# Page loads and regrouping in the compression, and where cross attention's row norms are made

## The diff under test

In the compression GpSimd regroups sequences 0 and 1 before it begins any load, and each of its later loads stands one sequence further back in its program; of sequence 2, SyncE loads pages 0 to 6 and GpSimd none. The sums of squares for cross attention's norms of 8 of the 9 tiles are made by ScalarE in the output projection, into a PSUM tile that nothing reads, and their means, roots and reciprocals are made there once for all; the last tile's norm is made in cross attention as before. There VectorE only scales the rows of the other 8.

```diff
@@ compress, sync
-                    ahead.load_pages(sp, q, range(N_SP), s_raw)
+                    ahead.load_pages(sp, q, range(N_SP if q >= RAW else n_pages - 1), s_raw)
@@ compress, gpsimd
                 for q in range(n_seq):
-                    if q == 1:
-                        ahead.load_pages(pool, RAW - 1, range(N_SP, n - 1), ahead.s_raw_pool)
...
                     for k in range(4 if q else 2):
...
                         nc.gpsimd.tensor_copy(pairs[:, q % 2, k], raw[q % RAW][:, k].rearrange("p r c d -> p c r d")
                                               ).then_inc(s_pair, 1)
-                    if q + RAW < DB:
-                        pool.wait_ge(s_pair, paired(q))
-                        if q == 0:
-                            pool.wait_ge(s_first, 2)
-                        ahead.load_pages(pool, q + RAW, range(N_SP, n - 1), ahead.s_raw_pool)
+                    if 1 <= q and q - 1 + RAW < DB:
+                        pool.wait_ge(s_pair, paired(q - 1))
+                        pool.wait_ge(s_first, 2)
+                        ahead.load_pages(pool, q - 1 + RAW, range(N_SP, n - 1), ahead.s_raw_pool)
@@ mix_out, gpsimd
+                nc.gpsimd.memset(nstat[:, :, 0:1], 1.0).then_inc(s_nz, 1)
@@ mix_out, scalar
+                def output_sum(j):
+                    r = rows(j)
+                    act.wait_ge(s_y, 2 * (j + 1))
+                    act.wait_ge(s_nz, 1)
+                    if j:
+                        act.wait_ge(s_ns, j)
+                    nc.scalar.activation(junk[0:r, :], x[0:r, tiles[j], :], ACT.Square,
+                                         accum_out=nstat[0:r, tiles[j], 0:1]).then_inc(s_ns, 1)
...
                 for j in range(NT):
...
+                    if j:
+                        output_sum(j - 1)
+                act.wait_ge(s_nm, 1)
+                nc.scalar.activation(nstat[:, :, 2:3], nstat[:, :, 1:2], ACT.Sqrt).then_inc(s_nr, 1)
@@ mix_out, vector
+                    if j == NT - 1:
+                        dve.wait_ge(s_ns, NT - 1)
+                        nc.vector.tensor_scalar(nstat[:, :, 1:2], nstat[:, :, 0:1], 1.0 / DM, EPS, ALU.mult, ALU.add
+                                                ).then_inc(s_nm, 1)
+                        dve.wait_ge(s_nr, 1)
+                        chain(nc.vector.reciprocal(nstat[:, :, 3:4], nstat[:, :, 2:3]))
@@ cross_attention, scalar
-                norm(0)
                 x_hi(0)
                 for c in range(KC):
                     weight_hi(c)
-                norm(1)
...
                 q_copy(1)
-                norm(2)
                 q_hi(1)
...
-                    if j + 3 < NT:
+                    if j + 3 == NT - 1:
                         norm(j + 3)
@@ cross_attention, vector, norm(p)
-                    dve.wait_ge(s_sum, p + 1)
-                    nc.vector.tensor_scalar(stat[0:r, i, 1:2], stat[0:r, i, 0:1], 1.0 / DM, EPS, ALU.mult,
-                                            ALU.add).then_inc(s_ms, 1)
-                    dve.wait_ge(s_sd, p + 1)
-                    chain(nc.vector.reciprocal(stat[0:r, i, 3:4], stat[0:r, i, 2:3]))
+                    if p:
+                        dve.wait_ge(s_tr, 2 * p)
+                    if p == NT - 1:
...
                     nc.vector.tensor_scalar(xs[0:r, :], x[0:r, i, :], stat[0:r, i, 3:4], None, ALU.mult).then_inc(s_xn, 1)
```

More of the change, by code:

```diff
@@ L1000, in _ @@
                 for q in range(n_seq):
-                    if q == 1:
-                        ahead.load_pages(pool, RAW - 1, range(N_SP, n - 1), ahead.s_raw_pool)
                     by_sp, by_pool, by_act = 0, 0, 0
                     for s in range(q % RAW, q + 1, RAW):
-                        by_sp += 1 if s == DB else n if s < RAW - 1 else N_SP
-                        by_pool += 0 if s == DB or s < RAW - 1 else n - 1 - N_SP
+                        by_sp += 1 if s == DB else n if s < RAW - 1 else n - 1 if s == RAW - 1 else N_SP
+                        by_pool += 0 if s == DB or s < RAW else n - 1 - N_SP
                         by_act += 0 if s == DB or s < RAW - 1 else 1
@@ L1011, in _ @@
                         pool.wait_ge(ahead.s_raw_pool[q % RAW], 16 * by_pool)
+                    if by_act:
                         pool.wait_ge(ahead.s_raw_act[q % RAW], 16 * by_act)
@@ L2108, in _, with mix_out @@
                         nc.vector.tensor_tensor(dst[HD:P], halves[HD:P, 1], other[HD:P], ALU.add).then_inc(s_od, 1)
-def mix_out(nc, t, x_of, aT, mT, x, raw, s_w, gT, s_c, s_next, s_pool_stored):
+def mix_out(nc, t, x_of, aT, mT, x, raw, s_w, gT, s_c, s_next, s_pool_stored, nstat):
     with ExitStack() as ctx:
@@ L2129, in mix_out @@
         acc = [[ph.ps(f"acc{k}{h}", [P, 512]) for h in range(2)] for k in range(2)]
+        junk = ph.ps("junk", [P, DM])
         psN = [ph.ps(f"psN{k}", [P, 2]) for k in range(2)]
@@ L2146, in mix_out @@
         s_y = ph.sem("half_added")
+        s_ns = ph.sem("output_squares_summed")
+        s_nz = ph.sem("output_sums_preset")
+        s_nm = ph.sem("output_mean_squares_made")
+        s_nr = ph.sem("output_roots_taken")
         s_dve = ph.sem("vector_chain")
@@ L2340, in __init__, with cross_attention @@
         self.s_g = nc.alloc_semaphore("mlp_gain_loaded")
-def cross_attention(nc, t, ident, o, x, raw, s_raw, mlp_loads, shared, mlp_in):
+def cross_attention(nc, t, ident, o, x, raw, s_raw, mlp_loads, shared, mlp_in, stat):
     scale = MD ** -0.5
@@ L2362, in cross_attention @@
         xT_lo = ph.sb("xT_lo", [P, KC, P], F32R)
-        stat = ph.sb("stat", [P, NT, 4])
         sm = ph.sb("sm", [P, 2, 4, MH])
@@ L2616, in norm @@
                                          accum_out=stat[0:r, i, 0:1]).then_inc(s_sum, 1)
-                    act.wait_ge(s_ms, p + 1)
+                    act.wait_ge(s_ms, 1)
                     nc.scalar.activation(stat[0:r, i, 2:3], stat[0:r, i, 1:2], ACT.Sqrt).then_inc(s_sd, 1)
@@ L2724, in norm @@
                     r = rows_of(i)
-                    dve.wait_ge(s_sum, p + 1)
-                    nc.vector.tensor_scalar(stat[0:r, i, 1:2], stat[0:r, i, 0:1], 1.0 / DM, EPS, ALU.mult,
-                                            ALU.add).then_inc(s_ms, 1)
-                    dve.wait_ge(s_sd, p + 1)
-                    chain(nc.vector.reciprocal(stat[0:r, i, 3:4], stat[0:r, i, 2:3]))
+                    if p:
+                        dve.wait_ge(s_tr, 2 * p)
+                    if p == NT - 1:
+                        dve.wait_ge(s_sum, 1)
+                        nc.vector.tensor_scalar(stat[0:r, i, 1:2], stat[0:r, i, 0:1], 1.0 / DM, EPS, ALU.mult,
+                                                ALU.add).then_inc(s_ms, 1)
+                        dve.wait_ge(s_sd, 1)
+                        chain(nc.vector.reciprocal(stat[0:r, i, 3:4], stat[0:r, i, 2:3]))
                     nc.vector.tensor_scalar(xs[0:r, :], x[0:r, i, :], stat[0:r, i, 3:4], None, ALU.mult).then_inc(s_xn, 1)
@@ L3424, in build @@
         x = top.sb("x", [P, NT, DM])
-        mix_out(nc, t, x_of, aT, mT, x, w_out_raw, s_w_out, gain, s_gain, s_cross_w, stored[1])
+        nstat = top.sb("cross_stat", [P, NT, 4])
+        mix_out(nc, t, x_of, aT, mT, x, w_out_raw, s_w_out, gain, s_gain, s_cross_w, stored[1], nstat)
         mix_scope.close()
@@ L3435, in first_mlp_loads @@
                 mlp_load(eng, t, up_raw, dn_raw, s_mlp_w, 0, k)
-        cross_attention(nc, t, ident, o, x, w_out_raw, s_cross_w, first_mlp_loads, shared, mlp_in)
+        cross_attention(nc, t, ident, o, x, w_out_raw, s_cross_w, first_mlp_loads, shared, mlp_in, nstat)
         y_p = o["y_prompt"].rearrange("a (i p) d -> (a i) p d", p=P)
```

## What the kernel has to compute

```python
# compressed branch of the sample group: 8 sequences of 8 pages of 128 raw K/V rows, then windows of 32 rows, stride 16
cmp_full = jnp.concatenate([cache_cmp[page_table].reshape(8, 1024, ...), cmp_kv], axis=1)
ck, cv = compress(cmp_full, p['pe_cmp'], p['w_cmp1'], p['w_cmp2'])
...
x = x + mix @ p['w_out']                                    # output projection, x is (1024 + 64) x 1024
xn = x * rsqrt(mean(x * x, -1) + EPS) * g_norm2             # the norm in question
x = x + cross_attend(xn, mem_kv, p['w_mq'], p['w_mo'])      # 4 heads, 256 memory tokens
x = x + relu(rms_norm(x, g_norm3) @ w_up) ** 2 @ w_down
```

## Where the time went without the edit

| | us |
|---|---|
| median of 3 runs (1909.86 to 1910.79) | 1910.24 |
| the profiled execution's own time | 1910.43 |
| its span | 1908.8 |
| TensorE busy in the span | 1754.0 (92%) |
| VectorE busy | 998.0 (52%) |
| ScalarE busy | 833.9 (44%) |
| GpSimd busy | 208.8 (11%) |
| mean granted TensorE clock, share of full | 0.959 |

### One profiled run, no edit

One profiled execution on the slowest core, in us unless ns is written; L12 is line 12 of the kernel. 1 busy time (PEld: TensorE's weight loads), 2 busy tenths in 40 slices (PEclk: granted clock), 3 DMA queues, 4 the chain that ended last, 5 costly groups with the idle time before them and its releaser, 6 DMA issues. The chain is left out here.

```text
span 1908.8 us, 26218 instructions
## 1 busy us (share of the span) xinstructions
PE 1754.0 (92%) x9612; PEld 1514.6 (79%) x9612; DVE 998.0 (52%) x1817; ACT 833.9 (44%) x1675; POOL 208.8 (11%) x349
## 2 busy tenths in 40 slices
PE   7997889788999968899799979999999999999997
PEld 5997866576777757678588869899989999899996
DVE  5533434477788865754543344444466454544444
ACT  5311433266677755421655344333345444433333
POOL 0001410143333311120000000000000000000000
PEclk9998879788999988999999999999999999999999
DMA  6722552000000015320131113333344443433331
GB/s 225 200 107 65 154 164 88 9 1 1 1 1 1 1 56 185 108 78 1 67 133 45 56 56 132 104 120 130 132 165 137 158 147 132 160 132 132 132 120 46
DMA packets 111520, 185.12 MB, mean 97 GB/s; under 512 B 19013, under 2 KB 80533, under 8 KB 111344
## 3 DMA queue, kind: packets, MB, share of 16 engines
q1 hardware_dynamic: 101736, 164.52, 25.4%
q0 software_dynamic: 5424, 17.40, 2.8%
q10 hardware_dynamic: 4256, 1.83, 0.5%
HBM read 175.24 MB, written 12.73 MB: 98 GB/s over the span
## 5 line engine op out<-in xcount | busy, mean ns | idle before, releaser
L3213 DVE TENSOR_TENSOR mlp_dn_lo<-top_w_out_raw,mlp_dn_hi 128x1024 fp32r<-128x1024 f32 x96 | 117.6, 1225 | 300.1 <-ACT mlp_dn_hi L3117 300.1
L3029 PE MATMUL mlp_psU<-mlp_xT_hi,mlp_up_hi 128*128 128x384 f32 (+1 forms) x768 | 252.8, 329 | 6.7 <-DVE mlp_up_lo L3207 6.7
L3029 PE MATMUL mlp_psU<-mlp_xT_hi,mlp_up_lo 128*128 128x384 f32 (+1 forms) x768 | 251.7, 328 | 0.0
L3029 PE MATMUL mlp_psU<-mlp_xT_lo,mlp_up_hi 128*128 128x384 f32 (+1 forms) x768 | 251.4, 327 | 0.0
L3117 ACT CAST mlp_dn_hi<-top_w_out_raw 128x1024 fp32r<-128x1024 f32 x96 | 100.6, 1048 | 270.4 <-PE mlp_acc L3051 186.7
L3051 PE MATMUL mlp_acc<-mlp_dn_lo,mlp_h_hi 128*128 128x512 f32 x512 | 200.7, 392 | 0.0
L3051 PE MATMUL mlp_acc<-mlp_dn_hi,mlp_h_lo 128*128 128x512 f32 x512 | 200.5, 392 | 0.0
L3051 PE MATMUL mlp_acc<-mlp_dn_hi,mlp_h_hi 128*128 128x512 f32 x512 | 199.4, 389 | 0.0
L3029 PEld LDWEIGHTS mlp_psU<-mlp_xT_hi,mlp_up_hi 128*128 128x128 f32 x768 | 144.9, 189 | 10.7 <-issue 5.7
L3029 PEld LDWEIGHTS mlp_psU<-mlp_xT_lo,mlp_up_hi 128*128 128x128 f32 x768 | 144.9, 189 | 3.1
L3029 PEld LDWEIGHTS mlp_psU<-mlp_xT_hi,mlp_up_lo 128*128 128x128 f32 x768 | 144.8, 189 | 0.0
(11 more groups left out here) (435 smaller groups left out, 3839.8 us busy)
## 6 DMA issues: line engine op xcount, KB each, us to landing
top_w_out_raw<-in_w_up SPq DMA_DIRECT2D x48, 1024.0 KB
top_w_out_raw<-in_w_down SPq DMA_DIRECT2D x48, 1024.0 KB
top_shared<-in_cache_mem_kv SPq DMA_DIRECT2D x8, 1024.0 KB, 5.1
qkv_w_raw<-in_w_in SPq DMA_DIRECT2D x8, 652.0 KB, 4.6
qkv_w_raw<-in_w_mkv SPq DMA_DIRECT2D x8, 512.0 KB, 6.3
qkv_x_t<-in_x_prompt POOLq DMA_DIRECT2D x8, 512.0 KB, 5.5
cmpin_raw<-in_cache_cmp_kv SPq DMA_DIRECT2D x32, 128.0 KB, 2.8
smp_win<-in_cache_win_kv SPq DMA_DIRECT2D x8, 512.0 KB
```

Source lines behind the costliest of these rows:

```text
L3029: m = nc.tensor.matmul(psU[n % 2][:, 0:w], a[:, u % 2, c, :], b[:, g % 2, c, 0:w], start=(c == 0 and n_pass == 0), stop=(c == KC - 1 and n ...
L3213: nc.vector.tensor_tensor(dn_lo[:, u % 2], dn_raw[:, k, a, :], dn_hi[:, u % 2].bitcast(F32), ALU.subtract).then_inc(s_dl, 1)
```

## Measured

New time over old: 0.9973, so close to no change.

Twenty runs of the changed kernel have a median of 1906.74 us, twenty of the kernel before 1910.82 us. The measured ratio is 0.9973, 95% interval 0.9964 to 0.9983: 5.2 us faster, between 3.2 and 6.9. The difference of the two medians, 4.1 us, lies within that. On the first measurement of before (1910.24 us) that ratio is 1905.1 us.

The account below looks back on a forecast made before the run. It took TensorE's waits, for GpSimd's regrouping in the compression and scaled rows in cross attention, as the bound: 3.4 + 1.8 + 1.8 = 7.0 us gained, 1903.2 us, 8 times in 10 between 1900.8 and 1906.5.

Parts of the forecast that it names:

- The compression gives 3.4 us, bound by the third sequence's pages: Compression: the third sequence's transposes start near 192.7 instead of 196.10, after SyncE's seven page issues; 3.4 us gained.
- the landing of the last page: Compression, third sequence: 3.4 us to landing, added after SyncE's seven issues end near 188.7, before 0.6 us for the first copy.
- Later sequences are regrouped ahead of TensorE, so the shift stays: Compression, later sequences: GpSimd regroups them before TensorE needs them, so the 3.4 us shift should stay.
- TensorE starts cross attention 1.8 us earlier: Start of cross attention: roots already made, scaling can start at 909.17 and TensorE near 910.0 instead of 911.76; 1.8 us.
- The third tile's wait of 1.80 us goes too: Cross attention, third tile: its scaling no longer waits behind a sum, so TensorE's 1.80 us wait goes.
- The loop's relief on ScalarE gives nothing beside a busy TensorE: Cross attention, later tiles: ScalarE loses sums and table loads, but TensorE is busy, so nothing is gained.
- the cross attention's 3.6 us: Cross attention: the two predicted gains of 1.8 us, at the first scaled rows and the third tile, counted whole in the sum.
- The output projection gains 1.3 us per tile on ScalarE, beside a busy TensorE: nothing: Output projection: added sums give ScalarE 1.3 us more work per tile, beside a busy TensorE, costing nothing.
- The 12 us that could have been lost: Output projection, rival: sums delay ScalarE's operand splits 1.3 us in each of 9 tiles, giving 1915 us; given little chance.

## Review

### Why the prediction was right in its direction and too large in its sum

The change makes the kernel 5.2 us faster (ratio 0.9973, 0.9964 to 0.9983). The main cause is GpSimd's order in the compression: it regroups the second sequence before any load, and TensorE's first product there starts 14.7 us after its first transposes instead of 19.1, 4.4 us earlier. The norms give 2.5 us at the start of cross attention and lose 1.7 us at its end, 0.9 net (217.3 against 218.2 us from the output projection's last addition to the MLP's first product). 4.4 and 0.9 make 5.3. These sizes come from one trace of each kernel. The times of the two halves alone, 2.9 us faster (0.8 to 5.2) for the compression and 0.8 us faster (2.9 faster to 1.5 slower) for the norms, agree with them but are too uncertain to show them.

- **"The compression gives 3.4 us, bound by the third sequence's pages."** Right in mechanism, too small by 1.0 us. The bound was where it was put: TensorE still waits 1.77 us for that sequence, and with GpSimd loading three of its pages again, behind its copies, the wait is gone and the first product comes 0.9 us earlier. The term that was mis-sized is the landing of the last page. The prediction added the 3.4 us of a load to the end of SyncE's last issue, but that time counts from the issue's start, and this load was also faster: issued from 187.97 to 188.44, its page had landed by 190.41 (2.4 us from the start), and GpSimd began to copy at 190.46, 2.0 us behind the end. What the prediction did not name is that with that wait gone a new one of TensorE, 3.41 us for VectorE, which splits weights first, bounds the next step.
- **"Later sequences are regrouped ahead of TensorE, so the shift stays."** Right: 4.4 us at the first product, and 4.97 us at the transposes of the sample group's last sequence (235.66 against 230.69), of which 0.56 us stood already at the first transposes, ahead of anything that the change touches in this stage. But one trace could not prove it: with the compression left as before, the stage took 80.3 us in one trace and 76.9 in another, and with the change's 73.3 to 76.0 in five.
- **"TensorE starts cross attention 1.8 us earlier."** It was 1.0 (3.6 against 4.6 us behind the last addition). The term was sized with a scaling of 0.74 us, as before, and it took 1.45 us, since VectorE now begins it together with GpSimd's memset. With the memset held back until the scaling was done it took 0.74 us and TensorE started 2.9 us behind the last addition, so 1.7 us of the 1.8 were there.
- **"The third tile's wait of 1.80 us goes too."** Right, the wait is gone; 0.53 us of a new one, for the queries' low part, came ahead of the first scores.
- **"The loop's relief on ScalarE gives nothing beside a busy TensorE."** Right as to the loop, 148.7 to 148.8 us in every trace. This is where the prediction stopped looking, and the step that failed is the one that let the cross attention's 3.6 us reach the end whole. Behind the loop TensorE works in short pieces with waits between them, and the granted clock fell to 0.5 (1.2 GHz) at the sample tile's back projection, so that the 29.6 us from the last value product to the MLP's first product became 31.3. All five kernels that had both the first and the third tile's waits shortened lost it (31.0 to 31.3 us); all three that kept the third tile's wait did not (29.5 or 29.6). Putting that one wait back removed the loss, and putting the norms of the last six tiles back did not. That puts the cause in when TensorE works and waits, not in the other engines' loop work. But each kernel has one trace, and elsewhere the clock differs between traces of the same work: in the compression it fell at another point in two traces of one program, and of the three kernels that have the third tile's wait it fell behind that wait in one. So a share of chance in the five and three is not excluded, and what makes 2 us of shift decide it stays open.
- **"The output projection gains 1.3 us per tile on ScalarE, beside a busy TensorE: nothing."** Right as far as the traces tell. From its first product to its last addition it took 108.3 us without the sums in one trace and 109.0 in another, and 108.2 to 109.7 in six with them. The 12 us that could have been lost, had the added sums delayed ScalarE's splits there, were not.

The forecast of 1903.2 us is 7.0 us of gain for 5.2 measured. The median of the changed kernel's runs, 1906.74 us, lies just above its range of 1900.8 to 1906.5; the ratio on the time before, 1905.1 us, lies within it.

### What to carry to other kernels

Where an engine both issues loads and feeds the critical one, look for work in its program that is ready and stands behind issues: moving it forward gave 4.4 us here, and the loads themselves needed no new owner. A gain at the start of a stage is only a gain once the stage's end has been read too, with the granted clock of the short pieces there: of 2.5 us, 0.9 were left, by one trace of each kernel. Size a change of a few microseconds by stretches between landmarks next to it, since the same program's compression differed by over 3 us between two traces.

### What the runs showed of the hardware

Where the clock fell went with TensorE's timing. Read from stretches of 2 us, it rose to full speed (2.4 GHz) at the start of cross attention 177.4 to 177.8 us ahead of the last value product in the three kernels whose clock held behind the loop, and 174.9 to 175.5 us ahead in the five whose clock fell. That distance marks how the waits stand; it is not itself the cause, as in the kernel with the third tile's norm back the clock had fallen and risen once more since. The Trainium skill, "TensorE: Matmul & The Clock Gate", section "What's actually happening", says that the chip's watch over TensorE's activity is free-running and does not restart with a kernel, so that the same kernel meets its steps at different points from run to run. The traces agree: in the compression the same 64 narrow products took 5.06 to 5.35 us in four traces with the change's compression and 3.89 in another.

VectorE's scaling of 64 rows from SBUF to SBUF took 1.45 us when GpSimd's memset of 0.95 us had begun 0.05 us earlier, and 0.74 us alone. The two begin together in five kernels, the changed one and four of the others, and it took 1.45 us in every one. The Trainium skill, "SBUF — State Buffer", section "SBUF: two separate sides", says that a VectorE operation in a mode that uses two ports and a GpSimd operation take a shared port pair as a lock, and that the later one waits for the other's whole instruction. The 0.71 us of delay agree with that in the main; they are 0.19 us short of the 0.90 us that the memset still had to run by the trace.
